# One cycle loop for prompt and sample attention, in place of two loops one after the other

## What was changed

The two loops become one of ten cycles. In cycles 0 to 7 TensorE makes the scores of sample c and then, from cycle 1 on, the values of sample c-1; around them stand two steps of the prompt, whose scores, transposes and values are one or two cycles apart. The values of a sample go in four column tiles of 32 rows with 128 columns each (before: two of 64 rows with 256 columns), so that one scaling takes the whole result. The scaled outputs of the samples are kept in free columns of `V` and transposed four at a time in cycles 8 and 9. The products of all samples' queries with the new keys are made once, ahead of the loop. Score banks in PSUM become single: one set for the prompt's scores, one for its transposes, and one that the sample's scores and transposes share. The scaled softmax row `Ps` and the transposed one `PTs` have one buffer instead of two. The cache gets 8 piece buffers instead of 7, one of them in two slots of the weight ring, whose own loads (`w_out`, first two units) are issued after the last sample's scores.

```diff
-        (p_, pt_, *pieces) = carve(SCR, 2 * (PAST + NS), 2 * 9 * P, 2048, 2048, 2048, 2048)
-        pieces += carve(LIN, 2048, 2048, 2048)
-        NPC = len(pieces)
-        Ps = tiles(p_, 2)
+        (p4, pt2, Ps, pt_, *pieces) = carve(SCR, 2560, 1792, PAST + NS, 9 * P, 2048, 2048, 2048)
+        pieces += [LIN[:, a:a + 2048] for a in (4096, 0, 2048)]
...
+        lent_piece = [ring_[:, a:a + 2048] for a in lent_at]
+        NPC = len(pieces) + 1
...
-        PTs = tiles(pt_, 2)
-        Os = LIN[:, 7168:7168 + P]
+        PTs = tiles(pt_, 9)
+
+        new_scores = V[:, 0, 0:NB * NS]
+        Os = [V[:, 1 + b // 4, b % 4 * P:b % 4 * P + P] for b in range(NB)]
+        s_negmax, s_den, s_rden = (SM[:, 2 * k:2 * k + 2] for k in range(3))
...
                         for at, (b, part) in enumerate(piece_order):
-                            if at == NPC:
-                                for first in range(2):
-                                    s = lent[L][first]
-                                    sp.dma_start(ring[:, s, 0:1024], d["w_out"][L, first]).then_inc(w_land[s], 16)
                             m, slot = cache_piece(L, b, part)
                             if at >= NPC:
 
                                 _, bb, pp = last_piece[m]
                                 sp.wait_ge((ssc_done, ssc_done, spv_half, spv_done)[pp], L * NB + bb + 1)
                             if part < 2:
-                                sp.dma_start(tiles(pieces[slot], 2), d["kcache"][L, b][:, 2 * part:2 * part + 2]).then_inc(piece_in[slot], 16)
+                                sp.dma_start(tiles(piece_at(L, slot), 2), d["kcache"][L, b][:, 2 * part:2 * part + 2]).then_inc(piece_in[slot], 16)
                             else:
                                 k = 4 * (part - 2)
-                                sp.dma_start(tiles(pieces[slot], 4), d["vcache"][L, b][:, k:k + 4]).then_inc(piece_in[slot], 16)
+                                sp.dma_start(tiles(piece_at(L, slot), 4), d["vcache"][L, b][:, k:k + 4]).then_inc(piece_in[slot], 16)
+
+                        sp.wait_ge(ssc_done, NB * (L + 1))
+                        for first in range(2):
+                            s = lent[L][first]
+                            sp.dma_start(ring[:, s, 0:1024], d["w_out"][L, first]).then_inc(w_land[s], 16)
...
+                def sample_turned(b):
+                    n = NB * L + b
+                    act.wait_ge(spt_ps, n + 1)
+                    if b:
+                        act.wait_ge(spv_done, n)
+                    nc.scalar.activation(PTs[:, 0:8, :], tiles(ps[:, 4:6, :].rearrange("p a t -> p (a t)"), 8), ACT.Copy)
+                    nc.scalar.activation(PTs[0:NS, 8, :], ps[0:NS, 7, 128:256], ACT.Copy).then_inc(spt_ready, 1)
+
+                for c in range(NB + 2):
+                    if c == 0:
+                        prompt_exp(0)
+                        prompt_exp(1)
+                    if c < NB:
+                        sample_exp(c)
+                    prompt_turned(2 * c - 2)
+                    prompt_out(2 * c - 3)
+                    if c < NB:
+                        sample_turned(c)
+                    if c:
+                        prompt_exp(2 * c)
+                    prompt_turned(2 * c - 1)
+                    prompt_out(2 * c - 2)
+                    if c:
+                        prompt_exp(2 * c + 1)
...
+                def prompt_scores(n):
+                    if 0 <= n < N_STEP:
                         hp, i = n // TT, n % TT
                         w = P * (i + 1)
-                        if n >= 2:
-                            pe.wait_ge(sc_free, n0 + n - 1)
+                        if n >= 1:
+                            pe.wait_ge(sc_free, n0 + n)
                         for c in range(0, w, 256):
                             e = min(c + 256, w)
                             for h in range(2):
                                 r = slice(h * DH, h * DH + DH)
-                                op = nc.tensor.matmul(ps[:, 2 * (n % 2) + h, c:e], QK[r, hp, i * P:i * P + P], QK[r, 4 + hp, c:e],
+                                op = nc.tensor.matmul(ps[:, h, c:e], QK[r, hp, i * P:i * P + P], QK[r, 4 + hp, c:e],
                                                       start=True, stop=True)
                         op.then_inc(sc_done, 1)
...
+                def prompt_turn(n):
+                    if 0 <= n < N_STEP:
+                        i = n % TT
+                        pe.wait_ge(pn_ready, n0 + n + 1)
+                        if n >= 1:
+                            pe.wait_ge(pt_ready, n0 + n)
+                        for h in range(2):
+                            for kb in range(i + 1):
+                                op = nc.tensor.transpose(ps[:, 2 + h, kb * P:kb * P + P], Pp[i][:, h, kb * P:kb * P + P], const["ident"])
+                        op.then_inc(pt_ps, 1)
...
+                def new_key_scores():
+                    pe.wait_ge(qs_ready, L + 1)
+                    for b in range(NB):
                         for hp in range(4):
                             o = slice(32 * hp, 32 * hp + 32)
-                            op = nc.tensor.matmul(ps[o, 2, 0:NS], Qs[:, b, hp, :], QK[:, 4 + hp, SEQ:T], start=True, stop=True)
-                        op.then_inc(ssc_done, 1)
-                    if 1 <= b <= NB:
-                        n = NB * L + b - 1
-                        pe.wait_ge(spt_ready, n + 1)
-                        if b >= 3:
-                            pe.wait_ge(smix_ready, n - 1)
-
-                        pt, out = tiles(PTs[:, q, :], 9), ps[:, 6 + q, :]
-                        for half in range(2):
-                            vc = tiles(piece_landed(pe, L, b - 1, 2 + half), 4)
-                            for c in range(4):
-                                for m in range(2):
-                                    r, e = slice(64 * m, 64 * m + 64), slice(256 * m, 256 * m + 256)
-                                    op = nc.tensor.matmul(out[r, e], pt[:, 4 * half + c, r], vc[:, c, e], start=(half, c) == (0, 0), stop=False)
-                            if half:
-                                for m in range(2):
-                                    r, e = slice(64 * m, 64 * m + 64), slice(256 * m, 256 * m + 256)
-                                    op = nc.tensor.matmul(out[r, e], pt[0:NS, 8, r], V[0:NS, TT, 512 + 256 * m:768 + 256 * m], start=False, stop=True)
-                            op.then_inc((spv_half, spv_done)[half], 1)
-
-                pe.wait_ge(smix_ready, NB * (L + 1))
+                            op = nc.tensor.matmul(ps[o, 4, b * NS:b * NS + NS], Qs[:, b, hp, :], QK[:, 4 + hp, SEQ:T], start=True, stop=True)
+                    op.then_inc(new_done, 1)
+
+                def sample_scores(b):
+                    n = NB * L + b
+                    kc = [tiles(piece_landed(pe, L, b, part), 2) for part in range(2)]
+                    if b:
+                        pe.wait_ge(spt_ready, n)
+                    else:
+                        pe.wait_ge(new_ready, L + 1)
+                    for a in range(2):
+                        for hp in range(4):
+                            o = slice(32 * hp, 32 * hp + 32)
+                            op = nc.tensor.matmul(ps[o, 4 + a, :], Qs[:, b, hp, :], kc[hp // 2][:, hp % 2, a * 512:a * 512 + 512], start=True, stop=True)
+                    op.then_inc(ssc_done, 1)
+
+                def sample_turn(b):
+                    n = NB * L + b
+                    pe.wait_ge(sp_ready, n + 1)
+                    for c in range(8):
+                        nc.tensor.transpose(ps[:, 4 + c // 4, (c % 4) * P:(c % 4) * P + P], Ps[:, c:PAST:8], const["ident"])
+                    if b:
+                        pe.wait_ge(os_ready, n)
+                    nc.tensor.transpose(ps[0:NS, 7, 128:256], Ps[:, PAST:PAST + NS], const["ident"]).then_inc(spt_ps, 1)
+
+                def sample_values(b):
+                    n = NB * L + b
+                    pe.wait_ge(spt_ready, n + 1)
+                    for half in range(2):
+                        vc = tiles(piece_landed(pe, L, b, 2 + half), 4)
+                        for c in range(4):
+                            for hp in range(4):
+                                r = slice(32 * hp, 32 * hp + 32)
+                                op = nc.tensor.matmul(ps[r, 7, 0:P], PTs[:, 4 * half + c, r], vc[:, c, hp * P:hp * P + P], start=(half, c) == (0, 0), stop=False)
+                        if half == 0:
+                            op.then_inc(spv_half, 1)
+                    for hp in range(4):
+                        r = slice(32 * hp, 32 * hp + 32)
+                        op = nc.tensor.matmul(ps[r, 7, 0:P], PTs[0:NS, 8, r], V[0:NS, TT, 512 + hp * P:512 + hp * P + P], start=False, stop=True)
+                    op.then_inc(spv_done, 1)
+
+                def turn_outputs(g):
+                    pe.wait_ge(os_ready, NB * L + 4 * g + 4)
```

(195 more changed lines are left out.)

## The program it belongs to

```python
parts = []
for window, dil in ((128, 1), (512, 4), (2048, 16)):      # keys gathered by stride
    s = einsum(q, k_gathered) * 64 ** -0.5                 # masked to the window
    m = max(s); p = exp(s - m)
    parts.append((m, sum(p), einsum(p, v_gathered)))
o = combine_dilations(parts)                               # by the softmax denominators
...
kc, vc = concat(cache_k[b], k_new[b]), concat(cache_v[b], v_new[b])   # for a sample
```

## Where the time went without the edit

| what | value |
|---|---|
| median of 3 runs | 2187.06 us (2186.88 to 2196.33) |
| profiled execution | 2184.18 us, its span 2182.5 us |
| busy share of the span: TensorE, VectorE, ScalarE | 92%, 46%, 37% |
| attention, first layer (first prompt score to first product of the output projection) | 359.40 to 501.00 us |
| cache pieces in the profile's list of DMA issues | 1024.0 KB each |

### Profiler output for the unedited kernel

How to read it: one execution, slowest core, us unless ns; L and a number is a source line. 1 busy time by engine, 2 the same in 40 slices (tenths; PEclk the granted TensorE clock), 3 DMA queues, 4 the chain that set the end, 5 groups by cost and what they waited for, 6 DMA issues and landing times. The chain is left out here.

```text
span 2182.5 us, 36267 instructions
## 1 busy us (share of the span) xinstructions
PE 2014.2 (92%) x15091; PEld 1722.8 (79%) x15091; DVE 1011.2 (46%) x1365; ACT 805.8 (37%) x1159; POOL 273.8 (13%) x330
## 2 busy tenths in 40 slices
PE   7999798789999999999999788789978999999997
PEld 6999686547899999998899777546777777777775
DVE  3244655541332322323235565542236666666664
ACT  3344332420222212213344322421225665566664
POOL 2000642000100000002000553000040110111001
PEclk9999889999999999999999889999989999999998
DMA  4542104293374357421452302293335777787874
GB/s 178 177 169 87 64 1 156 72 421 116 108 277 164 124 184 254 154 74 49 155 194 83 107 1 95 92 394 126 125 133 217 267 278 287 268 287 259 283 282 120
DMA packets 78409, 375.46 MB, mean 172 GB/s; under 512 B 10161, under 2 KB 10577, under 8 KB 69425
## 3 DMA queue, kind: packets, MB, share of 16 engines
q1 hardware_dynamic: 70992, 354.47, 44.4%
q0 software_dynamic: 7296, 19.23, 3.1%
HBM read 357.21 MB, written 84.37 MB: 202 GB/s over the span
## 5 line engine op out<-in xcount | busy, mean ns | idle before, releaser
L2116 DVE TENSOR_TENSOR expert_weights_lo<-weight_ring,expert_weights_hi 128x1408 fp32r<-128x1408 f32 (+1 forms) x141 | 203.3, 1475 | 101.0 <-ACT expert_weights_hi L1097 100.5
L1097 ACT ACTIVATE expert_weights_hi<-weight_ring 128x1408 fp32r<-128x1408 f32 (+1 forms) x144 | 178.2, 1262 | 98.3 <-PE ps L1615 98.3
L1177 PE MATMUL ps<-ffn_in_hi,weights_hi 128*128 128x288 f32 x704 | 209.4, 297 | 4.5 <-DVE weights_lo L1993 3.3
L1177 PE MATMUL ps<-ffn_in_lo,weights_hi 128*128 128x288 f32 x704 | 208.3, 296 | 0.0
L1177 PE MATMUL ps<-ffn_in_hi,weights_lo 128*128 128x288 f32 x704 | 207.8, 295 | 0.0
L1177 PE MATMUL ps<-proj_in_hi,proj_weights_hi 128*128 128x288 f32 x608 | 183.8, 302 | 0.0
L1615 PE MATMUL ps<-expert_weights_hi,item_in_hi 128*128 128x352 f32 x512 | 172.3, 337 | 9.2 <-DVE expert_weights_lo L2116 5.6
L1177 PE MATMUL ps<-proj_in_lo,proj_weights_hi 128*128 128x288 f32 x608 | 179.3, 295 | 0.0
L1177 PE MATMUL ps<-proj_in_hi,proj_weights_lo 128*128 128x288 f32 x608 | 178.7, 294 | 0.0
L1615 PE MATMUL ps<-expert_weights_hi,item_in_lo 128*128 128x352 f32 x512 | 166.5, 325 | 0.0
L1615 PE MATMUL ps<-expert_weights_lo,item_in_hi 128*128 128x352 f32 x512 | 166.1, 324 | 0.0
(11 more groups left out here) (333 smaller groups left out, 4222.2 us busy)
## 6 DMA issues: line engine op xcount, KB each, us to landing
weight_ring<-w_gu_moe SPq DMA_DIRECT2D x89, 704.0 KB, 6.4
ok_s<-kcache SPq DMA_DIRECT2D x16, 2032.0 KB, 9.9
ov_s<-vcache SPq DMA_DIRECT2D x16, 2032.0 KB, 9.6
weight_ring<-w_dn_moe SPq DMA_DIRECT2D x55, 512.0 KB, 5.8
residual<-w_gu_moe SPq DMA_DIRECT2D x39, 704.0 KB, 6.3
weight_ring<-w_gu SPq DMA_DIRECT2D x44, 512.0 KB, 3.6
scratch<-kcache SPq DMA_DIRECT2D x20, 1024.0 KB, 10.7
scratch<-vcache SPq DMA_DIRECT2D x20, 1024.0 KB, 12.3
```

Source lines behind the costliest of these rows:

```text
L1097: nc.scalar.activation(EWh[:, j % NW, 0:w], slot[:, 0:w], ACT.Copy).then_inc(ew_hi, 1)
L1177: op = nc.tensor.matmul(out, x, y, start=k == 0 and n == 0, stop=k == kn - 1 and n == 2)
L2116: v.tensor_tensor(EWl[:, j % NW, 0:w], slots[q][:, 0:w], EWh[:, j % NW, 0:w], ALU.subtract).then_inc(ew_split, 1)
```

## Forecast, written ahead of the run

The merged cycle was taken as 11 us, the largest of stream, TensorE and sample chain: eight make 88 us, plus 12 and 10, 110 for 141.6 us a layer. Saving 62 us in both, less 5, gave 2130 us, between 2106 and 2160.

## On the chip

Faster: a run takes 4.3% less time than it did.

The changed kernel took 2097.65 us (median of 4 runs, 2096.39 to 2099.15), the kernel before 2186.97 us: a ratio of 0.9568, 95% interval 0.9534 to 0.9601 (the two medians alone give 0.959). That is 89 us less, faster than the whole range that was forecast.

What follows compares the result with a forecast made beforehand.

Steps and rivals of the forecast that it cites:

- In neither part is TensorE full; the change fills the waits of one with the work of the other: Each layer's attention, 141.6 us: prompt steps wait for VectorE and ScalarE, samples follow a chain; merging fills these waits.
- the period of 8.15 us: Early samples in the kernel before: one sample's chain of scores, softmax, transposes and values, 441.27 to 449.42 us.
- A cycle costs the largest of stream, TensorE and the sample's chain, and I take 11 us: Merged loop: stream 10.1 us, TensorE 11 us with handovers, chain about 8.15 us plus what stands between; eight cycles 88 us.
- some 10 us: TensorE's work in a merged cycle: two prompt steps of about 2.1 us each, scores 1.9, values 2.0 to 3, transposes 1.4.
- One microsecond was then added for handovers: Merged cycle: TensorE's work of some 10 us becomes 11 us with handovers.
- The first landing, the new keys and the idle products add 12, the last cycles 10: Outside the eight cycles of a layer: first pieces' landing, new keys' products and idle products 12 us, two last cycles 10 us.
- 5 us off for a stream that catches TensorE waiting at times: Deduction from the saving of 62 us in both layers, for TensorE waiting on the cache stream; leaves 57 us.
- The stream's 10.1 us a sample: Cache stream's cost per merged cycle, from the old last samples' 10.07 us for four 1 MB pieces at 416 GB/s.
- 2.0 to 3 us in place of 3.67: TensorE's time for one sample's values in the merged cycle, against 3.67 us before.
- The way to a slower end: Single buffers string sample and prompt chains together: cycle 16 us or more, 150 us a layer, 2204 us; slower given 0.03.
- runs through the whole stage: Cache stream, which during 62 us of prompt did little beyond filling seven buffers, now runs throughout each layer's attention stage.

## Review

### Why the prediction was right on the way and wrong on the size

The forecast was 2130 us, between 2106 and 2160; measured were 2097.65 us. The direction was right, the size was not: a gain of 57 us was forecast and 89 came.

The main cause of the outcome is that the attention of the prompt and of the samples share one loop, so that each one's work stands in TensorE's waits of the other. With the values of a sample still in two column tiles, the merged loop took 2127.5 us, 59 us less than the kernel before, and TensorE's idle time in the stage went from 28.4 to 6.9 us in the first layer. Of the 59 us at most 10 may belong to the transposes of the outputs that are kept for the end (an estimate). The shorter values brought the other 30 us. With the loops apart again and everything else as changed, the kernel took 2193.5 us, no less than before. The stage went from 141.6 to 98.1 us a layer, and in its cycles TensorE is busy for 65.65 of 68.6 us.

The parts, each from a run:

| loops | values in | time, us |
|---|---|---|
| apart (before) | two column tiles | 2186.6 |
| apart (before) | four column tiles | 2180.9 |
| merged | two column tiles | 2127.5 |
| merged (the change) | four column tiles | 2097.7 |

- "In neither part is TensorE full; the change fills the waits of one with the work of the other": right as a whole, and the cause. With two column tiles in the merged loop TensorE had no wait in five cycles (57.61 of 57.80 us busy). It holds less for the samples than it sounds: at the period of 8.15 us TensorE waited only 0.4 us a sample. Its waits before were mostly the prompt's (13.5 us for ScalarE's copies, beside 12.5 us of idle products), 4.1 us at the first sample and the waits of the last ones.
- "A cycle costs the largest of stream, TensorE and the sample's chain, and I take 11 us": the step that failed. It measured 9.79 us. The sum of TensorE's work was put at "some 10 us"; it is 9.4 us: 1.75 for the scores (put at 1.9), 2.3 for the values (put at 2.0 to 3), 1.2 for the transposes of the sample (put at 1.4, where the eight of the widest prompt step take 1.09), and 4.2 for two prompt steps, as forecast. The sum added durations, which overlap, and not the times from start to start. One microsecond was then added for handovers, and all waits cost 0.4. Over eight cycles and two layers that is 2 x 8 x 1.2 = 19 us of the 32 us that were missed.
- "The first landing, the new keys and the idle products add 12, the last cycles 10": 10.4 and 9.3 us, 2.3 us less a layer or 5 us in both.
- "5 us off for a stream that catches TensorE waiting at times": about right in size, but it was taken off beside a cycle of 11 us, where the 9.79 us and the 10.4 us hold these waits already; that is 5 us more of the miss. TensorE waited 0.9 us for the stream in seven cycles, and with half of every cache piece loaded the kernel took 2093.6 us, 4 us less. The stream's 10.1 us a sample was read from the old loop as a floor, and a cycle goes under it: the stream starts with the stage, 10.6 us before the first sample's scores, and TensorE catches up with it only near the end (waits of 0.64 us at 430 and 0.34 us at 440). The rest of the 32 us is rounding in the sum (1 us) and 2 us that lie outside the stage.
- The values "2.0 to 3 us in place of 3.67": 2.3 us, right. What the forecast did not price apart is that these 2 us a sample are worth 30 us in the merged loop (2127.5 to 2097.7) and 6 us in the old one (2186.6 to 2180.9). In the old order they became a wait of 2.1 us for the exponential, since there TensorE has nothing else to do; in the merged loop the prompt's steps stand there. The Trainium skill, "TensorEngine Tiling (Array Packing)", Theoretical Speedup, gives up to 2x for a dimension of at most 64 and up to 4x for 32; between these two lies a factor of up to 2, and the trace agrees, with 4.26 us in two column tiles and 2.3 us in four, a factor of 1.9.
- The way to a slower end, single buffers that string the chains together, is real where nothing fills them: with the loops apart a sample took 10.24 us, 3.25 of them waits of TensorE for ScalarE. How much slower that is than two buffers in the same order is not shown: the DMA engines are full there too, and the last samples of the kernel before, with two buffers, took 10.07 us. Merged, those waits hold the prompt's steps.
- That the stream "runs through the whole stage" is so up to its last piece (DMA share 1.00 at 413 GB/s in cycles 1 to 7, against 153 GB/s during the prompt before), but it was not what held the old order back: with half of every cache piece loaded the kernel before took 2183.4 us, a ratio of 0.9970 (0.9944 to 0.9996). The Trainium skill, "DMA: Bandwidth & Descriptors", Bandwidth, lists 425 GB/s for a 16 MB load; the 413 GB/s of this trace, from 1 MB loads that follow one another, are close to it.

### What to carry to other kernels

When two loops each leave the same engine waiting, try them merged, and price the merged cycle as the sum of the fullest engine's work, from start-to-start times in the trace; add only the waits that the new order cannot fill (here 0.4 us of 9.8). A saving on an engine is worth its full price only where that engine is the limit, so price it in the new loop, not in the old. A transfer rate read from a loop is a floor for the loop only after the buffers that were filled ahead of it are counted.

### What was not expected of the hardware

In this case shorter work went together with a slower TensorE where it waits. With four column tiles in the old order, or with the loops apart, the 16 products of a sample's scores took up to 3.6 us in place of 1.92 us in several samples. The granted clock was 0.51 while such scores ran (475.4 to 478.7 with the loops apart), which is the lower of the two levels, 1.2 for 2.4 GHz; the kernel before had 1.00 (464 to 494 us). Before each of these scores with the loops apart, TensorE had been idle for 1.89 us, made the transposes, and been idle for 1.36 us more. With four column tiles in the old order two samples show the price: 7.52 us with scores at 1.9 us, 9.17 us with slow ones, and 8.14 us in the kernel before, so that a sample with slow scores was slower than before the change to the values. One of the last samples there had idle times of 1.54 and 0.65 us before its scores and yet made them in 1.92 us, so what decides is not shown. In the merged loop the clock stayed at 1.00 from the first sample's scores on, with no idle products after cycle 0.
